# Final store of y in eight pieces instead of one

### What is the reference?

```python
def rmsnorm(x, g):
    xf = x.astype(jnp.float32)
    y = xf * lax.rsqrt(jnp.mean(xf * xf, axis=-1, keepdims=True) + EPS)
    return (y * g.astype(jnp.float32)).astype(x.dtype)

def reference(...):
    hp, hs = x_prompt, x_sample
    for l in range(DEPTH):
        ...
        hp, sp = mixer_layer(hp, p_prompt[l], lw, pos_p, dsa_prompt, zero_p)
        ...
        hs, ss = mixer_layer(hs, p_sample[l], lw, pos_s, attend_s, st_s)
    y_prompt = rmsnorm(hp, final_g)
    y_sample = rmsnorm(hs, final_g)
    ...
```

### Which lines change?

VectorE signals after every second block, eight steps `y0` to `y7` in place of one, and SyncE waits for each in turn and stores the two blocks that are then scaled. The arithmetic is unchanged. Each of the 128 partitions gives a piece 4160 contiguous bytes, in place of 33,280 in one transfer.

```diff
-            sp.wait_ge(dve_done_last, dve_last.at(0, "y"))
-            sp.dma_start(outs["y"], h[:, :, :, :]).then_inc(s_y, 16)
-            sp.wait_ge(s_y, 16)
+            for g in range(KB // 2):
+                sp.wait_ge(dve_done_last, dve_last.at(0, f"y{g}"))
+                sp.dma_start(outs["y"][:, 2 * g:2 * g + 2], h[:, 2 * g:2 * g + 2]).then_inc(s_y, 16)
+            sp.wait_ge(s_y, 16 * (KB // 2))
...
             for k in range(KB):
                 last = dve.scalar_tensor_tensor(h[:, k], h[:, k], pr("final", k, k + 1), ub[0][:, :, :], ALU.mult, ALU.mult)
-            last.then_inc(dve_done_last, dve_last.step("y"))
+                if k % 2:
+                    last.then_inc(dve_done_last, dve_last.step(f"y{k // 2}"))
```

### Where does the old version spend its time?

How to read it: one execution, slowest core, us unless ns; L and a number is a source line. 1 busy time by engine, 2 the same in 40 slices (tenths; PEclk the granted TensorE clock), 3 DMA queues, 4 the chain that set the end, 5 groups by cost and what they waited for, 6 DMA issues and landing times.

```text
span 3309.6 us, 55543 instructions
## 1 busy us (share of the span) xinstructions
PE 2831.3 (86%) x21122; PEld 2695.1 (81%) x21122; DVE 1342.6 (41%) x2586; ACT 954.6 (29%) x1731; POOL 1093.5 (33%) x829
## 2 busy tenths in 40 slices
PE   4989878788978779999978997887889686998996
PEld 3989867777967779899978996877689576998996
DVE  4059345432333344333332781663032434431433
ACT  3212222212232243233332222221122323432431
POOL 2414312453321233244432342234333123232442
PEclk9979977899988779999987898898899788899998
DMA  3424421444431342333333344224536116232332
GB/s 140 118 59 113 157 62 51 135 144 145 137 128 51 90 139 68 101 93 92 92 104 92 85 116 138 58 74 146 172 93 204 47 52 175 62 98 87 90 91 87
DMA packets 179772, 346.25 MB, mean 105 GB/s; under 512 B 20928, under 2 KB 38096, under 8 KB 175104
## 3 DMA queue, kind: packets, MB, share of 16 engines
q1 hardware_dynamic: 155456, 285.44, 30.3%
q10 hardware_dynamic: 17856, 33.02, 2.7%
q0 software_dynamic: 6272, 25.17, 2.3%
HBM read 294.42 MB, written 49.14 MB: 104 GB/s over the span
## 4 chain that ended last, share of the span: by engine, by line
PE 75%; DVE 11%; ACT 4%; DMA 4%; issue 2%; SPq 2%; POOL 1%; DVEq 1%; ACTq 0%; POOLq 0%
PE gp L1014 59%; PE gp L1379 2%; DVE xl L1428 2%; PE pC L1221 2%; DMA raw<-in_w_in 1%; PE pC L1301 1%; PE pC L1323 1%; PE pC L1269 1%; DVE on L1452 1%; POOL sl L655 1%; PE pD L1094 1%; PE pA L1099 1%; PE pD L1096 1%; DVE sl L2006 1%; DMA m<-in_s_m 1%
## 5 line engine op out<-in xcount | busy, mean ns | idle before, releaser
L646 POOL TENSOR_TENSOR wl<-raw,wh 128x512 fp32r<-128x512 f32 x752 | 1023.9, 1366 | 2043.3 <-ACT wh L710 1999.0
L1014 PE MATMUL gp<-xh,wh 128*128 128x260 f32 x6016 | 1265.5, 293 | 123.6 <-POOL wl L646 66.0
L1014 PE MATMUL gp<-xl,wh 128*128 128x260 f32 x6016 | 1241.3, 289 | 0.0
L1014 PE MATMUL gp<-xh,wl 128*128 128x260 f32 x6016 | 1239.8, 289 | 0.0
L1014 PEld LDWEIGHTS gp<-xh,wh 128*128 128x128 f32 x6016 | 966.9, 196 | 136.6 <-issue 97.8
L1014 PEld LDWEIGHTS gp<-xl,wh 128*128 128x128 f32 x6016 | 960.8, 195 | 0.0
L1014 PEld LDWEIGHTS gp<-xh,wl 128*128 128x128 f32 x6016 | 957.6, 194 | 0.0
L710 ACT ACTIVATE wh<-raw 128x512 fp32r<-128x512 f32 x752 | 470.3, 631 | 1535.8 <-PE gp L1014 1447.9
L2035 DVE TENSOR_TENSOR ub<-ub,sl 128x520 f32<-128x520 f32 x32 | 32.5, 1014 | 223.8 <-ACT ub L990 223.8
L1813 DVE MAX8 sl<-sl 40x8 f32<-40x1025 f32 x64 | 78.2, 1221 | 19.6 <-DMA sl<-tmp_scores 8.4
L1815 DVE FIND_INDEX8 sl<-sl 40x8 uint32<-40x1025 f32 x64 | 77.5, 1211 | 0.0
(11 more groups left out here) (404 smaller groups left out, 2661.6 us busy)
## 6 DMA issues: line engine op xcount, KB each, us to landing
raw<-in_w_in SPq DMA_DIRECT2D x496, 256.0 KB, 3.1
raw<-in_w_out SPq DMA_DIRECT2D x128, 256.0 KB, 3.0
raw<-in_w_gate SPq DMA_DIRECT2D x128, 256.0 KB, 3.0
out_u<-ub ACTq DMA_DIRECT2D x124, 260.0 KB, 2.1
sl<-out_u SPq DMA_DIRECT2D x28, 1040.0 KB, 11.2
sl<-tmp_usr SPq DMA_DIRECT2D x24, 256.0 KB, 7.4
h<-in_x SPq DMA_DIRECT2D x4, 1040.0 KB, 8.0
tmp_mix<-sl SPq DMA_DIRECT2D x4, 1040.0 KB, 5.1
```

Source lines behind the costliest of these rows:

```text
L646: pool.tensor_tensor(wl[s][:, :, :], raw[s][:, :, :], wh[s][:, :, :].bitcast(F32), ALU.subtract)\
L1014: last = pe.matmul(gp[q][:, j, 0:HALF], w[s][:, k, :], x[:, k0 + k, j, :], start=(start and k == 0 and w is wh and x is xh), stop=(stop an ...
```

### How fast was the old version?

| | us |
|---|---|
| timed executions | 3312.27, 3315.58, 3321.07 (median 3315.58) |
| profiled execution, span from first to last instruction | 3309.6 |
| busy: PE / DVE / ACT / POOL | 2831.3 / 1342.6 / 954.6 / 1093.5 |
| chain that ended last: PE / DVE / DMA | 75% / 11% / 4% |
| share of the DMA engines' time, hardware queue q1 | 30.3% |

### What happened to the run time?

New time over old: 0.9966, so close to no change.

The changed kernel takes 3303.71 us (median of 14 executions, 3297.23 to 3311.86) against 3314.85 us (median of 14, 3307.13 to 3321.07). The ratio is 0.9966 with a 95% interval of [0.9956, 0.9977]: some 11 us faster, 0.34%, with an interval of 0.23% to 0.44%. The profiled execution took 3301.5 us, of which 3299.7 us are its span from the first to the last instruction.

The account below looks back on a forecast made before the run. The prediction took the serial end as what counts: 10.82 us of scaling, then a landing of 11.3 us. Cutting that landing to 2.9 us saves 8.4 us of 3315.58 us; forecast 3307.0 us, range 3302.5 to 3311.5 us.

Parts of the forecast that it names:

- The exposed landing: At the program's end, after scaling, only one 520 KB piece's landing stays exposed: 2.9 us in place of 11.3 us.
- Whether seven pieces are gone in time: During scaling, a piece takes 1.2 us against 1.35 us between pieces, so seven have left, or nearly, at about 3297.9 us.
- The doubt about the rate: Stores at the end might move at 266 GB/s, 2.0 us per piece; backlog about 4.6 us, gain only some 4 us.
- The way to a slower kernel: Final pieces served strictly one after another, eight times 2.9 us, ending at 3311.6 us, for about 3318 us; slower chance 0.04.
- the side of 0.3%: Whole kernel's time against a 0.3% (9.95 us) threshold: chances faster beyond it 0.30, within 0.66, slower beyond 0.04.
- the bound: At the program's end, the mechanism's gain cannot pass 11.3 - 2.1 = 9.2 us, below 0.3% (9.95 us).

### Why was the prediction right in direction and size, and what it missed?

**The main cause is the overlap of the store with the scaling.** Before, one store of 4160 KB was issued after all sixteen blocks were scaled, and its landing of 11.3 us was all exposed. With the change all pieces but the last are issued during the 10.82 us of scaling; the seventh lands some 1.3 us behind its end, while the eighth is already under way, and what is exposed is the landing of one piece, 2.6 to 2.7 us. The difference, 8.6 us, is what the stretch from the first scaling instruction to the end of the span lost: 22.5 us before, 13.9 us after. SyncE's own wait for the last landing fell by the same 8.6 us, from 10.4 to 1.8 us. With the same eight pieces all held until the last block was scaled, the stretch was 23.0 us and the time that of the kernel before (ratio 0.9997, interval [0.9984, 1.001]). With the store cut into two halves the stretch was 17.5 us, as a last landing of 6.3 us says. The Trainium skill (DMA: Bandwidth & Descriptors, section Rules for kernel authors) advises to issue a transfer early, compute, and wait late. The traces agree, by these 8.6 us.

**The exposed landing.** For the one piece that stays exposed the prediction took 2.9 us, between two estimates of 2.7 and 3.1 us; measured were 2.6 to 2.7 us. The estimate by the large store's own rate was the better one. The predicted gain of 8.4 us was 8.6 us in the trace.

**Whether seven pieces are gone in time.** The prediction gave a piece 1.2 us to go out, against 1.35 us between pieces, and so expected no backlog. The conclusion held: with only the last piece stored and the others left out, stretch (13.9 us) and landing (2.6 us) were the same. The size did not: its rate of 443 GB/s, read as bursts with pauses from slices of 0.6 us, is 429 GB/s by the engines' busy time (4.26 MB in 9.9 us), and the pieces took 10.5 us together, 1.31 us each. Against the 1.34 us between the issues (3287.2 to 3296.6 us, seven steps) the margin was some 0.03 us and not 0.15 us: what kept a backlog from growing was far less than it had reckoned.

**The doubt about the rate.** Its doubt, 266 GB/s from the difference between a store of 260 KB and one of 1040 KB to another tensor, was unfounded here. The pieces moved at 354 to 423 GB/s in the full slices of the trace, as fast as they became ready, and at 374 to 430 GB/s when all eight stood ready. The trace before could have told this: the 5.1 us of the 1040 KB store are the median of four landings, two of 4.4 us and two of 5.8 and 5.9 us, and in the stretch of the one of 5.8 us its bytes moved at some 400 GB/s. Why those two landed later no run shows.

**The way to a slower kernel.** It would have needed the pieces to be served one after the other, each with its full latency. They were not: each landed 2.7 us after its issue while the next was issued 1.34 us behind it, and from the first issue at 3287.2 us to the end at 3299.7 us the eight took 12.5 us, where eight times 2.7 us would be 21.6 us. The end that the prediction gave for this case, 3311.6 us, lies 2.0 us behind the end of the span before, 3309.6 us, and not 2.4 us; nothing hung on it.

**What it missed is the side of 0.3%.** The prediction said that the mechanism cannot give more than 9.2 us, below the 9.95 us that are 0.3%, and put its greatest chance, 0.66, on a change within 0.3%. The measured ratio of 0.9966 lies just past it, and 3303.71 us is 3.3 us under the 3307.0 us that were forecast, though inside the range. Some 0.7 us of that are the kernel before, whose median is 3314.85 us over fourteen executions and was 3315.58 us over the three that the prediction had. The mechanism kept to the bound: the stretch at the end gave 8.6 us. What the ratio shows beyond it, some 2.7 us, is not found at the end of the two traces; there 1.3 us of difference lie ahead of the scaling, where nothing was changed. The interval of the ratio, 7.6 to 14.6 us, holds 8.6 us, and the kernel with only the last piece stored, whose end is as short, came out at 6.6 us (3311.9 times 1 - 0.9980), with an interval of 2.6 to 10.6 us. A steady gain beyond 8.6 us is therefore not shown, and not excluded; the scatter of the executions is wide enough for it (3297.23 to 3311.86 us after the change).

### What carries over to other kernels?

A store that ends a program can be worth splitting where an engine produces its data piece by piece: here the gain was the landing of the whole less the landing of the last piece, 11.3 - 2.7 = 8.6 us. Check first that a piece goes out faster than the next becomes ready (here 1.31 against 1.34 us, which is close), and take the time of a piece from the engines' busy share of a stretch and not from single slices. The cut in two already brought 5.0 of the 8.6 us. Cutting without issuing earlier brought nothing (a stretch of 23.0 us against 22.5 us).

### What was not expected of the hardware?

- **Issuing took longer when the stores stood ready together.** With the eight stores spaced 1.34 us apart, an issue took SyncE 0.33 us; with all eight ready at once the median issue took 1.18 us, up to 1.24 us, and the eight took 7.89 us in place of the 2.7 us that eight times 0.33 us would be. A piece moved in about 1.33 us there (10.6 us for eight), so the issues came nearly at the pace of the transfers. What holds the queue back the traces do not show. A landing then took 4.9 us at the median in place of 2.7 us, with the same bytes.
- **A fixed part and a rate describe all three sizes of this store.** From 520 KB in 2.6 us and 4160 KB in 11.3 us the rate is 3727 kB / 8.7 us, about 428 GB/s, and the fixed part 2.6 - 1.24 = 1.36 us. For 2080 KB that makes 1.36 + 4.98 = 6.3 us, as measured. For a DMA issued from GpSimd the Trainium skill (DMA: Bandwidth & Descriptors, section Anatomy of one DMA) gives about 2.0 us and 436 GB/s. For this store, which SyncE issues, the rate of 428 GB/s nearly agrees, and the fixed part of 1.36 us is shorter.
- **The untouched part of the program moves by nearly as much as the change.** In the five profiled executions the scaling began at 3278.85, 3280.52, 3285.76, 3286.30 and 3287.09 us, behind the same work: 8.2 us apart. The mean granted TensorE clock goes along with the time, though loosely: among the executions of the changed kernel the shortest, 3297.23 us, had 0.897, the longest, 3311.86 us, 0.888, but one of 3307.11 us had 0.896. That the clock is the cause is not shown. For an effect of 8.6 us the stretch in the trace is the sharper measure.
